# One weight load of an expert stage is issued behind a wait instead of ahead of it

## What was changed

Step i = 2 of `load_over` now issues the last down unit of pair 3 (`load_last`, with its wait) ahead of unit 1 of pair 4; before, it came ahead of unit 2 of pair 4. Steps 3 and later had this order already; steps 0 and 1 issue it at their end.

```diff
                 for u in range(4):
-                    if (i == 2 and u == 2) or (i >= 3 and u == 1):
+                    if i >= 2 and u == 1:
                         load_last()
                     if i + 2 < PAIRS:
                         sp.wait_ge(main.w13_used, 4 * n + u + 1)
```

## The computation

```python
def hier_moe(x, w_group, w_expert, w1, w3, w2):
    ...
    y = jnp.zeros_like(t)
    for e in range(N_EXPERTS):
        h = jax.nn.silu(t @ w1[e]) * (t @ w3[e])
        y = y + combine[:, e:e + 1] * (h @ w2[e])
    return y.reshape(B, S, D)

def reference(x, ...):
    for i in range(DEPTH):
        ...                      # rmsnorm, qkv, rope or window bias, attention
        x = x + o @ w_o[i]
        x = x + hier_moe(rmsnorm(x, ln_ffn[i]), w_group[i], w_expert[i], w1[i], w3[i], w2[i])
    return x
```

## Where the time went without the edit

| | |
|---|---|
| median of 3 | 668.18 us (666.62 to 669.57) |
| profiled execution | 666.62 us, span 664.7 us |
| TensorE matmul (PE) busy | 635.9 us, 96% of the span |
| VectorE, ScalarE, GpSimd busy | 202.2, 177.0, 71.3 us |
| bytes moved | 229.61 MB, mean 345 GB/s |
| DMA, share of the span in use by the weight queue | 86.3% |
| costliest lines | L1304 (w1 and w3 products), L1331 (down product) |

### One profiled run, no edit

The page is one execution under the profiler, slowest core; times in us unless marked ns, Lnnn a source line. Parts: engine busy times, 40 slices in busy tenths (PEclk is TensorE's granted clock), DMA queues, the critical chain, the costliest instruction groups (busy, mean ns, idle before and its releaser), DMA issues.

```text
span 664.7 us, 8023 instructions
## 1 busy us (share of the span) xinstructions
PE 635.9 (96%) x2987; PEld 282.6 (43%) x2987; DVE 202.2 (30%) x614; ACT 177.0 (27%) x425; POOL 71.3 (11%) x85
## 2 busy tenths in 40 slices
PE   8999899999999999999999897999999999999995
PEld 6445445633433533433444443465343343343332
DVE  3454523502302302301234655234212212212202
ACT  2137551302202202202222555321202202212212
POOL 0016450000000000000010676200000000000000
PEclk9999999999999999999999999999999999999998
DMA  9999708499999999999999992595999999999991
GB/s 333 281 301 422 275 1 328 178 392 423 420 422 416 369 426 421 422 422 421 395 263 274 410 375 55 173 360 221 424 420 422 413 425 366 425 422 421 422 392 66
DMA packets 42882, 229.61 MB, mean 345 GB/s; under 512 B 8207, under 2 KB 8497, under 8 KB 18274
## 3 DMA queue, kind: packets, MB, share of 16 engines
q1 hardware_dynamic: 41212, 224.66, 86.3%
q0 software_dynamic: 1312, 4.23, 2.1%
q10 hardware_dynamic: 326, 0.31, 0.1%
HBM read 228.10 MB, written 1.08 MB: 345 GB/s over the span
## 4 chain that ended last, share of the span: by engine, by line
PE 87%; DVE 5%; POOL 2%; ACT 2%; issue 1%; DMA 1%; ACTq 0%; DVEq 0%; POOLq 0%
PE ps L1304 33%; PE ps L1331 17%; PE ps L1086 11%; PE ps L1168 6%; PE ps L1283 5%; PE ps L1271 4%; POOL attw L413 2%; PE ps L1121 2%; PE ps L1150 2%; PE ps L1137 1%; PE ps L1313 1%; PE ps L1235 1%; DVE attw L799 1%; DMA ring<-in_sinks_dram 1%; ACT attw L530 1%
## 5 line engine op out<-in xcount | busy, mean ns | idle before, releaser
L1304 PE MATMUL ps<-ring,work 128*64 128x512 f32 x512 | 111.3, 592 | 0.0
L1304 PE MATMUL ps<-attw,work 128*64 128x512 f32 x512 | 111.2, 592 | 0.0
L1086 PE MATMUL ps<-attw,work 128*128 128x512 f32 x192 | 87.3, 597 | 0.3 <-DVE work L695 0.3
L1331 PE MATMUL ps<-ring,work 128*64 128x512 f32 x384 | 85.5, 594 | 1.1
L931 DVE COPY work<-ps 32x512 f32<-32x512 f32 x64 | 43.7, 683 | 105.6 <-PE ps L1331 105.2
L1304 PEld LDWEIGHTS ps<-attw,work 128*64 128x64 f32 x512 | 36.8, 137 | 73.1 <-issue 73.1
L923 DVE TENSOR_TENSOR work<-work,ps 128x512 f32<-128x512 f32 x16 | 11.0, 688 | 185.7 <-PE ps L1304 185.7
L1304 PEld LDWEIGHTS ps<-ring,work 128*64 128x64 f32 x512 | 36.6, 137 | 72.2 <-issue 72.0
L601 ACT COPY work<-ps 32x512 f32<-32x512 f32 x64 | 36.9, 576 | 106.8 <-PE ps L1331 106.4
L413 POOL TENSOR_SCALAR attw<-attw,stat 128x256 f32<-128x256 f32 x64 | 59.0, 934 | 50.1 <-DVE stat L814 49.9
L1168 PE MATMUL ps<-attw,work 128*128 128x512 f32 x128 | 59.7, 601 | 0.6 <-issue 0.5
(11 more groups left out here) (149 smaller groups left out, 480.5 us busy)
## 6 DMA issues: line engine op xcount, KB each, us to landing
ring<-in_w_dram SPq DMA_DIRECT2D x112, 1024.0 KB, 16.2
attw<-in_w_dram SPq DMA_DIRECT2D x80, 1024.0 KB, 16.6
attw<-in_w_qkv_dram SPq DMA_DIRECT2D x4, 2048.0 KB, 20.3
attw<-in_w_o_dram SPq DMA_DIRECT2D x8, 1024.0 KB, 22.3
attw<-in_w_qkv_dram SPq DMA_DIRECT2D x4, 1024.0 KB, 14.1
ring<-bias_rows POOLq DMA_DIRECT2D x16, 256.0 KB, 6.9
x_sb<-in_x_dram SPq DMA_DIRECT2D x2, 512.0 KB, 5.7
out_dram<-x_sb SPq DMA_DIRECT2D x2, 512.0 KB, 4.1
```

What stands on the lines that cost most here:

```text
L1086: last = pe.matmul(ps[:, g, :], xT[:, k, P * tt:P * tt + P], wqkv[part][:, k, :], start=(k == 0), stop=(k == KB - 1))
L1304: last = pe.matmul(ps[64 * e:64 * e + 64, 6 + which, :], xg[:, k, c:c + 2 * SLOTS], w13(which, k // 4)[:, e, k % 4, :], start=(k == 0), st ...
L1331: last = pe.matmul(ps[64 * e:64 * e + 64, half, :], hT[:, k, 64 * e:64 * e + 64], w2(kh)[:, e, k % 2, 512 * half:512 * half + 512], start= ...
```

## On the chip

The edit cost 0.72% of the run time.

The changed kernel takes 673.13 us (median of 9, 670.95 to 675.18) against 668.18 us before (median of 9, 666.62 to 671.09): ratio 1.0072, 95% interval 1.005 to 1.0094. It is slower by 4.95 us at the medians, outside the forecast range. The profiled execution took 671.43 us, with a span of 669.5 us.

What follows compares the result with a forecast made beforehand. The prediction took TensorE to bound the expert stage; a 2.8 us load delay against 1.9 us of slack should cost layer 1 about 1 us and layer 0 0 to 1 us, giving 669.2 us, range 667.0 to 672.5.

Steps and rivals of the forecast that it cites:

- Nothing to gain, since no product waits for a load before the change: Expert stage: TensorE busy 4.00 of 4.00 us, no load waited for, so nothing can be gained on the chain.
- Some 5 us of idle DMA engines at pair 2's end, 2.2 us of it given back one pair later: Layer 1, step i = 2: DMA idle about 5 us longer; 2.2 us of lost transfer at 552 to 560 us comes back.
- The last loads then land 2.8 us late, against 1.9 us of slack: Layer 1's end: a 2.8 us delay reaches the last unit, landing about 648.1 and read from 650.0, slack 1.9 us.
- Layer 0 loses 0 to 1 us: Layer 0: delay less than or the same as layer 1's, its gap at 228 to 232 us worth 2.0 us; loss 0 to 1 us.
- The sum of 1 us: Whole kernel: layer 1 loses about 1 us, layer 0 0 to 1 us, no gain elsewhere; 669.2 us predicted.
- The strongest way to slower: Executions like the 669.57 us one: slack already used up, both layers pay 2 x 2.8 us, some 674 us; slower 0.20.

Runs made afterwards that it cites:

- the second comparison: The changed kernel measured once more, unaltered, against the kernel before: 673.06 us (median of 8) against 667.98 us (19 runs), ratio 1.0061 (1.0039 to 1.0083).

## Review

### Why the prediction was wrong

**The main cause.** Putting the wait for pair 2's end one unit earlier leaves the DMA engines with nothing to do for 5.0 us in each layer, in place of 0.2 us; 2.0 to 2.2 us come back because the next gap is filled; the rest makes all later loads of the layer late, and the last one lands 3.3 us (layer 0) and 3.7 us (layer 1) late. The products of pair 7, the last pair, had 2.0 and 1.9 us to spare and now wait for them. The two expert stages grew by 1.37 and 1.94 us, together 3.3 us, in the trace of the changed kernel (1.52 and 1.74 in a second one). That is the shown part of the 4.95 us between the medians. With the order and the gap kept, but 2.1 MB less to load behind it in each layer, the kernel took 669.24 us against 668.93 before, and no product waited. With only half of the unit (1.05 MB) held back, the gap was 2.4 to 2.6 us and the time 668.02 against 667.98 us. With the change in one layer alone, that layer's stage grew (1.13 or 1.83 us) and the other's did not.

Point by point:

- *Nothing to gain, since no product waits for a load before the change.* Right. Even taking 4.2 MB of loads from the kernel before gave nothing (ratio 1.0012, interval 0.9989 to 1.0034).
- *Some 5 us of idle DMA engines at pair 2's end, 2.2 us of it given back one pair later.* Right: 5.0 us in either layer, and the later windows went from 350 and 260 GB/s to 422 and 424. The issues of SyncE in the changed kernel's timeline show the cause:

```profile
508.07 4.24 SPq L307 DMA_DIRECT2D ring<-in_w_dram  x4
...
531.64 5.26 SPq L307 DMA_DIRECT2D ring<-in_w_dram  x10
```

  Between 512.3 and 531.6 us nothing is issued; four half units of 2.5 us and what was queued ahead last only until 528 us. The Trainium skill, page "DMA: Bandwidth & Descriptors", section "Anatomy of one DMA — SWDGE (gpsimd) path", says that the DMA engines themselves don't wait on semaphores and any such wait is at the issuing sequencer. The trace agrees: one wait of SyncE also held back the units of w1 and w3 whose places were free since pair 2's products with them were done (its next step, a scatter, starts at 521.76 us in the chain).
- *The last loads then land 2.8 us late, against 1.9 us of slack.* The mechanism was right and the term too small. The bytes come as late as forecast: compared from the same product on, what has been moved lags by 2.7 us in layer 0 and 2.6 us in layer 1, and stays so from the filled gap to the end. But a product waits for the landing. In layer 1 the last two half units landed 18.3 and 21.3 us after their issue, at 651.3 and 654.7 us, where they had landed 15.5 and 17.6 us after it, at 645.6 and 648.1. Less the 2.86 us by which pair 7 itself started later, the first half is 2.8 us late and the second 3.7 us. A product needs both. Why a landing lags more than the bytes is not shown. In layer 0, counted in the same way, they are 3.2 and 3.3 us late (landing 20.8 us after issue in place of 17.5), against 2.0 us of slack. Lateness less slack, 3.3 - 2.0 = 1.3 and 3.7 - 1.9 = 1.8 us, gives nearly the measured 1.37 and 1.94 us. The forecast looked at the last unit alone. The last w3 unit of pair 7 was late too: its second half landed at 311.5 us before and at 316.2 us in the changed kernel, 3.2 us later for the pair, against some 2.2 us of slack. This wait comes first and holds about 1.1 of layer 0's 1.37 us and 0.9 of layer 1's 1.94 us, so an earlier down unit alone would have saved only the rest.
- *Layer 0 loses 0 to 1 us.* This step failed outright: it cost 1.37 us. I let its delay be "less or the same" because the gap that is filled there is the smaller one, 2.0 us. That is the wrong way round, as a smaller gap gives less back: 5.0 - 2.0 = 3.0 us, more than layer 1's 2.8. Its new gap is as long as layer 1's (3.6 + 1.4 us) and its slack is 2.0 us.
- *The sum of 1 us.* 1 us for layer 1 and next to nothing for layer 0 was the difference of two numbers of nearly equal size (2.8 and 1.9 us); an error of 0.9 us in the first doubled layer 1's loss, and layer 0's was left out of the middle value. The sum should have stood at 1 us per layer with an error as large as itself.
- *The strongest way to slower (slack used up in ordinary executions, some 674 us).* The measured 673.13 us is close to its number, but that is luck: the traced execution before had 1.9 to 2.1 us of slack, and the changed kernel's lost 3.3 us in its stages. A long execution need not have its slack used up: one of 673.01 us, with the change in layer 1 alone, still took 199.78 us in layer 0's experts and waited for no load there.

What stays open: at the medians the change costs 4.95 us, and 5.1 us in the second comparison, of which the traces hold 3.3 us. Both intervals reach down to it or nearly (1.005 is 3.3 us, 1.0039 is 2.6 us), and the two layers alone add up to 3.5 us. By the means, 4.8 us (673.20 less 668.39) and 4.5 us, 1.3 to 1.5 us are left over. Part of that may be a draw of clocks (see below): in the second comparison the granted clock over a whole execution was 0.9935 in the mean for the changed kernel and 0.9949 for the kernel before, by my estimate 0.0014 x 668 = 0.9 us. The rest may be a loss in executions that were not traced; no run tells these apart.

### What to carry to other kernels

Where one sequencer issues all loads, a wait moved ahead of a load holds back everything behind it: work out how long the queue lasts without that load, subtract what the next gap gives back, and compare the rest with the smallest time between the landing and the use of any later load, in the stretch up to where the queue next runs empty. A busy product engine at the gap proves nothing; the price stands pairs later, and there is none until the lead is used up. When lateness and slack are nearly equal, their difference is worth no more than the error of either, and the range has to say so.

### What the runs showed of the hardware that was not expected

The kernel's own spread has steps, and the traces put the larger part of them down to TensorE's granted clock in code that the change doesn't touch. The first 20 us of three traces (before, changed, changed in layer 0 alone):

```profile
0.00:20.00 20.00, 18.02 (x67) 11.60 (x68) 7.64 (x38) 4.79 (x10) 0.19 (x4) 1.00 0.94 342
```

```profile
0.00:20.00 20.00, 17.39 (x63) 11.03 (x64) 6.64 (x34) 4.37 (x8) 0.19 (x4) 0.91 0.95 343
```

```profile
0.00:20.00 20.00, 17.00 (x59) 11.05 (x59) 5.59 (x28) 3.99 (x7) 0.19 (x4) 0.83 0.94 342
```

With a granted clock of 1.00, 0.91 and 0.83 of full speed, a mean over its two levels of 1.2 and 2.4 GHz, the first expert product starts at 128.81, 130.33 and 131.91 us: up to 3.1 us of a difference between executions. The kernel with half the unit held back had 0.91 and 130.32 us, the kernel before with less to load 0.83 and 132.05 us, so this belongs to no variant. The clock is not all: the changed kernel with less to load, also at 1.00, started its first expert product at 128.10 us, because a small load at the very start landed 0.7 us earlier; and of the kernel before, executions with the same mean clock of 0.998 took 666.3 to 666.7 us or 668.8 to 669.0 us. The kernel with the change in layer 1 alone had a second such stretch in layer 1's attention:

```profile
400.00:410.00 10.00, 7.67 (x40) 4.23 (x40) 4.33 (x22) 4.58 (x16) 7.03 (x9) 0.84 0.56 126
```

The part between its expert stages took 128.22 us. The kernel before with less to load had the same (0.85, and 128.15 us); the six other traces have 126.7 us there. That is why two single traces can differ by 4.8 us of span with only 3.3 us of it due to the change, and why stages were compared here and not spans.

The last load of a burst was also later than its bytes: in layer 1 of the changed kernel nearly all bytes were moved about 2.7 us later than before relative to the pair (by 652.6 against 647.0 us, less 2.86 us), the last half unit landed 3.7 us later. A few packets trail behind, at 653.3 to 653.5 us against 647.3 to 647.5 us; why is not shown.
